# A two-block transformer layer: rounded halves for the sums of squares of the first attention, an input in quarters, and three moved takes and scalings

## The edit

- Sums of squares of the first attention, for heads 1 to 7 of queries and keys and for all 8 head outputs: ScalarE copies the squares into a rounded half SH, VectorE subtracts it into SL, and TensorE sums SH and SL with rounded ones in two matmuls instead of one matmul in full 32 bits. Head 0's queries and keys stay as they were. TensorE's portions of other work around these sums are shifted.
- The input X lands in quarters, the first of them ahead of the first weight tile; TensorE transposes two chunks instead of four before the first product.
- The first bank of the recurrent branch is taken inside the last head of the first attention, and no longer after its end.
- In the window attention ScalarE multiplies the probabilities by the inverse sums, which VectorE did before; VectorE only makes the inverse.
- Some semaphores are merged.

```diff
-            def load_x(half):
...
+            def load_x(part):
+                own = slice(part * 2 * P, (part + 1) * 2 * P)
+                sp.dma_start(XTOK[:, :, own], x[:, own].rearrange("(t p) d -> p t d", p=P)
+                             ).then_inc(S_[f"x_landed{part}"], 16)
+
+            load_x(0)
             load("qkv", 0, 0, cols(w["w_in"], 0))
-            load_x(0)
-            load_x(1)
+            for part in range(1, 4):
+                load_x(part)
...
             def qk_stat1(h, n, side):
-                pe.wait_ge(S_["a_qk_sq"], 2 * h + 1 + side)
-                stat("a", n + side, halves[:], M1["SQ"][:, side, :])
+                if h == 0:
+                    pe.wait_ge(S_["a_qk_sq"], 1 + side)
+                    stat("a", n + side, halves[:], M1["SQ"][:, side, :])
+                    return
+                pe.wait_ge(S_["a_qk_lo"], 6 * h - 1 + side)
+                pe.wait_ge(S_["a_stat_free"], n + side)
+                mm(STAT[:], halvesr[:], M1["SH"][:, side, :], start=True, stop=False)
+                mm(STAT[:], halvesr[:], M1["SL"][:, side, :], start=False, stop=True
+                   ).then_inc(S_["a_stat"], 1)
...
             def out_stat1(h, n):
-                pe.wait_ge(S_["a_o_sq"], h + 1)
-                stat("a", n, ones[:], M1["SQ"][:, 2, :])
+                pe.wait_ge(S_["a_o_sq"], 3 * h + 3)
+                pe.wait_ge(S_["a_stat_free"], n)
+                mm(STAT[:], onesr[:], M1["SH"][:, 0, :], start=True, stop=False)
+                mm(STAT[:], onesr[:], M1["SL"][:, 0, :], start=False, stop=True).then_inc(S_["a_stat"], 1)
...
-            for e in range(4):
+            for e in range(2):
                 x_transposed(e)
...
-                if e < 4:
-                    x_transposed(e + 4)
+                if 1 <= e < 7:
+                    x_transposed(e + 1)
...
+            def square_hi1(h, side):
+                n = 4 * h - 2 + 2 * side
+                act.wait_ge(S_["a_qk_sq"], n + 1)
+                A(M1["SH"][:, side, :], M1["SQ"][:, side, :], ACT.Copy).then_inc(S_["a_qk_sq"], 1)
...
+            def square_lo1(h, side):
+                dve.wait_ge(S_["a_qk_sq"], 4 * h + 2 * side)
+                V.tensor_tensor(M1["SL"][:, side, :], M1["SQ"][:, side, :],
+                                M1["SH"][:, side, :].bitcast(F32), ALU.subtract).then_inc(S_["a_qk_lo"], 1)
...
                 if not last:
                     take_qk1(h + 1, 1)
+                    square_lo1(h + 1, 0)
                 for n in range(4):
                     probs_lo("a", M1, KIND1, h, n)
                     if n == 1 and not last:
+                        square_lo1(h + 1, 1)
                         norm_qk1(h + 1, 3 * h + 2, 0)
                     if n == 1 and h:
                         out_lo1(h - 1)
+                    if n == 1 and last:
+                        own.mark(V.memset(XR[:, 0:3], 0.0))
+                        conv_take(("first", 0, 0))
...
+                def scale_probs(i):
+                    act.wait_ge(S_["f_inverse"], 4 * h + i + 1)
+                    at, wide = KIND_SWA.offset(i), (i + 1 - KIND_SWA.first(i)) * P
+                    for part in range(2):
+                        p = M2["PR"][:, part, at:at + wide]
+                        last = A(p, p, ACT.Copy, scale=RS[:, 2 * i + part:2 * i + part + 1])
+                    last.then_inc(S_["f_probs"], 1)
...
-                    return scale_probs(M2, KIND_SWA, i, two)
+                    return V.reciprocal(RS[:, 2 * i:2 * i + 2], two)
```

More of the change, by code:

```diff
@@ L231, in program @@
         ones = sb("ones", [P, P])
+        onesr = sb("onesr", [P, P], F32R)
+        halvesr = sb("halvesr", [P, P], F32R)
         ABOVER = sb("ABOVER", [P, P], F32R)
@@ L295, in attention_memory @@
             if tag == "a":
-                m["RQ"] = sb(tag + "RQ", [P, 3, S])
+                m["RQ"] = sb(tag + "RQ", [P, 2, S])
                 m["SQ"] = sb(tag + "SQ", [P, 3, S])
@@ L306, in attention_memory @@
                 m["OR"] = sb(tag + "OR", [P, S])
+                m["SH"], m["SL"] = sb(tag + "SH", [P, 2, S], F32R), sb(tag + "SL", [P, 2, S], F32R)
             return m
@@ L436, in _ @@
             sp.dma_start(VROWS[0:r, 0, :], w[name].rearrange("(r c) -> r c", c=P)).then_inc(S_["gain_landed"], 16)
-            def load_x(half):
-                sp.dma_start(XTOK[:, :, half * S:(half + 1) * S],
-                             x[:, half * S:(half + 1) * S].rearrange("(t p) d -> p t d", p=P)
-                             ).then_inc(S_[f"x_landed{half}"], 16)
+            def load_x(part):
[3 more added lines that the diff above has]
+            load_x(0)
             load("qkv", 0, 0, cols(w["w_in"], 0))
-            load_x(0)
-            load_x(1)
+            for part in range(1, 4):
+                load_x(part)
             load("qkv", 0, 1, cols(w["w_in"], D))
@@ L467, in _ @@
             sp.wait_ge(*once("brow_rows"))
-            sp.dma_start(scr, BROW[:]).then_inc(S_["brow_stored"], 16)
-            sp.wait_ge(S_["brow_stored"], 16)
+            sp.dma_start(scr, BROW[:]).then_inc(S_["brow_then_mem"], 16)
+            sp.wait_ge(S_["brow_then_mem"], 16)
             for h in range(2):
@@ L537, in _ @@
                     sp.dma_start(MTOK[:], w["mem_2"].rearrange("(t p) d -> p t d", p=P)
-                                 ).then_inc(S_["mem_landed"], 16)
+                                 ).then_inc(S_["brow_then_mem"], 16)
             for h in range(0, 4):
@@ L588, in clear_keys @@
             def clear_keys(tag, M, zeros):
-                nc.gpsimd.memset(zeros, 0.0).then_inc(S_[tag + "_zeros"], 1)
-                pool.wait_ge(S_[tag + "_zeros"], 1)
+                nc.gpsimd.memset(zeros, 0.0).then_inc(S_["zeros"], 1)
+                pool.wait_ge(S_["zeros"], {"a": 1, "f": 2}[tag])
                 for part in range(2):
@@ L712, in x_transposed @@
             def x_transposed(e):
-                if e % 4 == 0:
-                    pe.wait_ge(S_[f"x_landed{e // 4}"], 16)
+                if e % 2 == 0:
+                    pe.wait_ge(S_[f"x_landed{e // 2}"], 16)
                 if e >= 4:
@@ L789, in attend @@
                 pe.wait_ge(S_[tag + "_qk_hi"], 2 * h + 22 if kind is KIND_SWA else 6 * h + 6)
-                pe.wait_ge(S_[tag + "_qk_lo"], 2 * h + 12 if kind is KIND_SWA else 4 * h + 4)
+                pe.wait_ge(S_[tag + "_qk_lo"], {KIND1: 6 * h + 4, KIND_FOX: 4 * h + 4, KIND_SWA: 2 * h + 12}[kind])
                 for t in range(8):
@@ L805, in attend @@
                     run(steps, share[0][t] if kind is KIND1 else share[0])
-                    if t == 1 and late_stat:
+                    if t == 2 and late_stat:
                         late_stat()
@@ L814, in attend @@
                 if stats:
+                    run(steps, 2)
                     stats(0)
@@ L881, in head1 @@
                 if h == 0:
-                    steps, share = steps0, ((2,) * 8, 18, (4, 4), 3)
+                    steps, share = steps0, ((2,) * 8, 18, (6, 0), 3)
                 elif last:
@@ L886, in head1 @@
                 else:
-                    steps, share = chain(*[from_h("qkv", h + 1, j) for j in range(3)]), ((3,) * 4 + (4,) * 4, 22, (5, 5), 2)
+                    steps, share = chain(*[from_h("qkv", h + 1, j) for j in range(3)]), ((3,) * 4 + (4,) * 4, 22, (8, 0), 2)
                 attend("a", M1, KIND1, h, steps, share,
@@ L1040, in mem_transposed @@
                 if m == 0:
-                    pe.wait_ge(S_["mem_landed"], 16)
+                    pe.wait_ge(S_["brow_then_mem"], 32)
                 if m >= 2:
@@ L1247, in _ @@
                 if e == 3:
-                    act.wait_ge(S_["x_landed0"], 16)
-                    act.wait_ge(S_["x_landed1"], 16)
+                    for part in range(4):
+                        act.wait_ge(S_[f"x_landed{part}"], 16)
                 if e in (3, 4, 5, 7):
@@ L1309, in after @@
                 def after(t):
-                    if t == 1 and h:
-                        rsqrt_stat("a", 3 * h + 1, 1.0 / P, M1["RQ"][:, 2, :])
+                    if t == 2 and h:
+                        rsqrt_stat("a", 3 * h + 1, 1.0 / P, M1["RQ"][:, 0, :])
                     if t == 3 and h:
@@ L1315, in after @@
                         square1(h + 1, 0)
+                        square_hi1(h + 1, 0)
                 exps("a", M1, KIND1, h, v_hi, after)
@@ L1324, in head1 @@
                     if n == 1 and not last:
+                        square_hi1(h + 1, 1)
                         rsqrt_stat("a", 3 * h + 2, 1.0 / 64, M1["RQ"][:, 0, :])
@@ L1330, in head1 @@
                 act.wait_ge(S_["a_out_taken"], h + 2)
+                if h:
+                    act.wait_ge(S_["a_o_sq"], 3 * h)
                 A(M1["SQ"][:, 2, :], M1["OR"][:], ACT.Square).then_inc(S_["a_o_sq"], 1)
+                act.wait_ge(S_["a_o_sq"], 3 * h + 1)
+                A(M1["SH"][:, 0, :], M1["SQ"][:, 2, :], ACT.Copy).then_inc(S_["a_o_sq"], 1)
```

(45 more changed lines are left out.)

## The computation

```python
def rmsnorm(x, g):
    x32 = x.astype(jnp.float32)
    y = x32 * lax.rsqrt(jnp.mean(jnp.square(x32), axis=-1, keepdims=True) + EPS)
    return (y * g.astype(jnp.float32)).astype(x.dtype)

def diff_attention(q, k, v, q_g, k_g, rel_bias, lam, subln_g, lambda_init):
    q = rmsnorm(q, q_g)
    k = rmsnorm(k, k_g)
...
        logits = jnp.where(rel >= 0, logits, -jnp.inf)
        p = jax.nn.softmax(logits, axis=-1)
        attn = p[:, :, 0] - lam * p[:, :, 1]
...
    out = rmsnorm(out, subln_g) * (1.0 - lambda_init)
...
def swa_sink_branch(q, k, v, rel_bias, sink):
...
    m = jnp.maximum(logits.max(axis=-1), sink_l)
    p = jnp.exp(logits - m[..., None])
    denom = p.sum(axis=-1) + jnp.exp(sink_l - m)
    p = p / denom[..., None]
```

## The kernel as it stood

| what | before |
|---|---|
| time, median of 2 runs | 1940.0 us (1939.14 to 1940.87) |
| the profiled execution: time, span | 1940.66 us, 1938.9 us |
| TensorE matmuls (PE) busy | 1902.6 us, 98% of the span |
| VectorE (DVE) busy | 993.8 us, 51% |
| ScalarE (ACT) busy | 520.3 us, 27% |
| GpSimd (POOL) busy | 1273.1 us, 66% |
| chain that ended last | PE 93%, DVE 5%, ACT 1%, issue 1% |
| VectorE, one 128x512 difference into a rounded half (L1860) | 0.69 us |
| ScalarE, one 128x512 copy into a rounded half (L1335) | 0.63 us |
| sums of squares at L746, matmul records | 30 for queries and keys, 16 for outputs, two to a sum |

### One profiled run, no edit

The page is one execution under the profiler, slowest core; times in us unless marked ns, Lnnn a source line. Parts: engine busy times, 40 slices in busy tenths (PEclk is TensorE's granted clock), DMA queues, the critical chain, the costliest instruction groups (busy, mean ns, idle before and its releaser), DMA issues.

```text
span 1938.9 us, 23277 instructions
## 1 busy us (share of the span) xinstructions
PE 1902.6 (98%) x8887; PEld 1570.0 (81%) x8887; DVE 993.8 (51%) x1507; ACT 520.3 (27%) x1037; POOL 1273.1 (66%) x1036
## 2 busy tenths in 40 slices
PE   8999999999999999999999999999999999999997
PEld 6777778888888888888888878888799888888886
DVE  5787768873452213147876784222665652123124
ACT  5666544331121102022345332111322211011012
POOL 5454469887777766677543446777687777677663
PEclk9999999999999999999999999999999999999999
DMA  5222123343333333333322322332533333333321
GB/s 169 76 77 68 47 69 105 93 120 97 94 92 97 98 98 98 98 98 92 83 55 66 87 61 77 98 98 71 151 103 108 94 99 94 97 94 98 98 82 60
DMA packets 341313, 177.38 MB, mean 91 GB/s; under 512 B 14469, under 2 KB 338219, under 8 KB 341204
## 3 DMA queue, kind: packets, MB, share of 16 engines
q1 hardware_dynamic: 338978, 173.14, 31.2%
q10 hardware_dynamic: 2226, 2.76, 0.7%
HBM read 173.75 MB, written 2.13 MB: 91 GB/s over the span
## 4 chain that ended last, share of the span: by engine, by line
PE 93%; DVE 5%; ACT 1%; issue 1%; DMA 0%; DVEq 0%; SPq 0%
PE bank L682 27%; PE bank L678 27%; PE bank L680 27%; PE bank L777 2%; PE bank L800 2%; PE bank L766 1%; PE bank L746 1%; PE bank L1029 1%; PE bank L1031 1%; PE bank L1030 1%; DVE aPR L1790 1%; PE bank L1095 1%; DVE aPR L1788 1%; PE bank L1115 1%; DMA XTOK<-in_x 0%
## 5 line engine op out<-in xcount | busy, mean ns | idle before, releaser
L618 POOL TENSOR_TENSOR WL<-RAW,WH 128x512 fp32r<-128x512 f32 (+2 forms) x662 | 901.6, 1383 | 27.7
L614 POOL TENSOR_SCALAR WH<-RAW 128x1024 fp32r<-128x1024 f32 (+3 forms) x331 | 362.0, 1094 | 608.3 <-PE bank L682 545.7
L678 PE MATMUL bank<-HH,WH 128*128 128x512 f32 x1560 | 617.1, 396 | 4.5 <-DVE XR L1873 4.5
L682 PE MATMUL bank<-HH,WL 128*128 128x512 f32 x1560 | 615.4, 395 | 0.0
L680 PE MATMUL bank<-HL,WH 128*128 128x512 f32 x1560 | 615.4, 394 | 0.0
L678 PEld LDWEIGHTS bank<-HH,WH 128*128 128x128 f32 x1560 | 294.0, 188 | 64.7 <-issue 9.5
L682 PEld LDWEIGHTS bank<-HH,WL 128*128 128x128 f32 x1560 | 293.8, 188 | 61.0 <-issue 3.4
L680 PEld LDWEIGHTS bank<-HL,WH 128*128 128x128 f32 x1560 | 294.0, 188 | 58.8 <-issue 3.1
L1950 DVE TENSOR_TENSOR X<-X,bank 128x512 f32<-128x512 f32 x80 | 55.0, 687 | 209.6 <-PE bank L682 209.6
L678 PE MATMUL bank<-UH,WH 128*128 128x512 f32 x256 | 99.6, 389 | 0.0
L680 PE MATMUL bank<-UL,WH 128*128 128x512 f32 x256 | 99.6, 389 | 0.0
(11 more groups left out here) (401 smaller groups left out, 3087.6 us busy)
## 6 DMA issues: line engine op xcount, KB each, us to landing
RAW<-in_w_in SPq DMA_DIRECT2D x107, 512.0 KB, 3.7
RAW<-in_w_up SPq DMA_DIRECT2D x32, 512.0 KB, 3.9
RAW<-in_w_down SPq DMA_DIRECT2D x32, 512.0 KB, 4.0
RAW<-in_w_ffn_gate SPq DMA_DIRECT2D x22, 512.0 KB, 3.7
RAW<-in_w_ffn_up SPq DMA_DIRECT2D x22, 512.0 KB, 3.7
RAW<-in_w_xkv SPq DMA_DIRECT2D x16, 512.0 KB, 3.8
RAW<-in_w_ffn_down SPq DMA_DIRECT2D x16, 512.0 KB, 4.0
RAW<-in_w_proj_attn SPq DMA_DIRECT2D x8, 512.0 KB, 4.0
```

The lines of the kernel that those rows point to most:

```text
L614: nc.gpsimd.tensor_scalar(WH[:, s, 0:k, :], RAW[:, s, 0:k, :], 1.0, 1.0, ALU.mult, ALU.mult).then_inc(S_[f"hi_made{s}"], 1)
L618: nc.gpsimd.tensor_tensor(WL[:, s, half, :], RAW[:, s, half, :], WH[:, s, half, :].bitcast(F32), ALU.subtract).then_inc(S_[f"unit_cut{s}"], 1)
L678: mm(psum[s][:, 0:n], WH[:, s, k, :], hi(k), start=(k == 0), stop=False)
L682: last = mm(psum[s][:, 0:n], WL[:, s, k, :], hi(k), start=False, stop=(k == tiles - 1))
```

## Measured

The kernel now needs 0.67% more time.

The kernel became slower: 1952.78 us median (1951.61 to 1954.02) against 1939.25 us before (median of the 8 runs beside it), a ratio of 1.0067 with a 95% interval of 1.0057 to 1.0078. That is 13.5 us more, where 14.5 us less had been forecast.

A forecast was written before the change was run, and what follows sets the result against it. The prediction took TensorE, busy for 98% of the span, to bound the kernel. Its terms, 9 (sums) + 2 (start) + 3 (recurrent branch) + 2.5 (window attention) - 2 (new waits) = 14.5 us less, gave 1925.5 us, range 1918 to 1934.

The forecast's parts named there:

- the 2 us counted as a gain at the start: First transposes: they wait 5.5 us for X; half as much data ahead of them should recover about 2 us.
- What leaves its stream counts in full: First attention's heads: TensorE is busy 25.66 of 26 us, so 22 cheaper sums give about 9 us.
- 2 us for new waits: Heads: charge of 2 us in all for waits that the copies and differences on ScalarE and VectorE might add.
- The price of a pair: Sums of squares in the heads: two matmuls of the rounded kind would cost 0.46 us, against 0.86 for a sum before.
- The rival that the prediction named: Heads: copies and differences in series with norms and next scores; seven heads lose about 4 us each, near 1952 us; no own chance.
- 2.0 instead of 2.5: Window attention: its share of the 5.4 us behind row maxima falls when VectorE loses the scalings, 2.5 us gained.
- The 3 that were counted: Start of the recurrent branch: the 4.5 us wait goes, but first gates then wait for the convolution, so 3 us gained.
- 7 net for the halves: Heads: about 9 us from 22 cheaper sums, less 2 us charged for new waits.

The follow-up runs named there:

- the four edited kernels: The changed kernel with transposes four ahead (1939.72 us), with plain sums for queries and keys (1945.19), with both edits (1933.16), with the second low half earlier (1947.32).

## Afterwards

### Why the prediction was wrong

**The main cause.** The kernel became slower because the change that was to start it earlier took away TensorE's lead at the start. The prediction counted there only the wait for X (5.5 us, of which 2 should come back). That wait did shrink, by 2.9 us. But with two transposed chunks ahead of the first product, and then one just before the product that uses it, the products of the six later chunks wait for transpose, high half and low half in series: six waits of 6.6 us in sum, in the profiled execution a clock that fell in the gaps, and the sum of the first norm at 36.5 instead of 26.7 us. With only the four-chunk lead put back, quarters and all else kept, the kernel took 1939.7 instead of 1952.8 us: 13.1 us, nearly the 13.5 by which the kernel had become slower, and 11.2 of them lie at the start. The step that failed is the 2 us counted as a gain at the start: that part of the change was priced by the wait that it aims at, and the loop beside it in the diff, which sets how far ahead TensorE works, was not priced at all. Measured, the start lost 9.8 us.

**Rounded halves.** "What leaves its stream counts in full", 0.40 us for each of 22 sums, with 2 us for new waits: this step failed too, and the sign was wrong for the 14 sums of queries and keys. The load was forecast well: VectorE was to be busy for 22.4 us a head and was for 22.40 in a window of 26. The price of a pair was nearly right (0.46 us for outputs; 0.57 for queries and keys). But a 98% busy TensorE still had one stretch in every head, between the transposes and the third matmul of the values, that was timed by a chain through ScalarE and VectorE: 8.05 us in the kernel before, which TensorE's own work almost filled. Work taken from TensorE in there buys idle time, and the second copy and difference, with the later place of the second sum in TensorE's order, lengthened the chain to 9.26 us (8.50 in the one head where that difference took 0.68 us and not 1.54). With the sums of queries and keys as plain matmuls in their old places again the kernel took 1945.2 us, 7.6 less; with the same instructions in an earlier place it took 1947.3, 5.5 less. The rival that the prediction named, copies and differences in series with the norms, was thus the true one in kind; its price was too high (4 us a head against the 1.2 measured in the chain). That it named 1952 us and the kernel took 1952.8 is chance: it reached this with some 28 us lost in the heads, where 5.8 were lost, and without the 9.8 of the start.

**The recurrent branch and the window attention** came near the forecast: 2.2 us instead of 3, and 2.0 instead of 2.5. At the branch the first gates wait 2.5 us for the convolution, which had been seen coming, so the wait itself gave back 2.0 of its 4.5 us. What the forecast left out is the clock behind it. In the kernel before, matmuls lay 0.43 us apart for 4 us behind that wait, and a window there shows a granted clock of 0.74 (from:to, length, busy us of TensorE's matmuls and weight loads, VectorE, ScalarE and GpSimd, granted clock, DMA share, GB/s):

```profile
247.00:260.00 13.00, 8.47 (x27) 6.56 (x27) 7.36 (x12) 4.50 (x6) 0.00 (x0) 0.74 0.00 0
```

The changed kernel's profiled execution has such a stretch behind its shorter wait, and the four edited kernels have none: in them the branch gained 3.7 us. The 3 that were counted thus lie between the two by luck. In the window attention TensorE's wait for row maxima went from 3.3 to 1.3 us when VectorE lost the scalings.

**The sum.** Forecast: 2 for the start, 7 net for the halves, 3, 2.5. Measured in the traces: -9.8, -5.8, 2.2, 2.0. The kernel became slower mainly at the start, but the forecast missed by about as much in the heads (12.8 us) as at the start (11.8). With the four-chunk lead and the plain sums for queries and keys both put back the kernel took 1933.2 us, 7.0 less than the 1940.2 of the kernel before beside it, so the remaining parts are worth having.

### What to carry to other kernels

When an order of issue changes, count how many steps lie between an operand's making and its use, and hold that lead against the length of the chain that makes it; a shorter first wait is a bad trade for a lost lead. On an engine that is busy for 98%, look inside the repeated stretch for the place where it only just covers a chain on other engines: work saved there bought nothing here, and steps added to that chain cost TensorE time although both other engines had room. Try such a step at an earlier place in the slower engines' order before giving it up.

### What the runs showed of the hardware

VectorE's difference of two SBUF operands took very different times. The view of one tile (aSL) in the kernel after, first the queries' and keys' differences, then the outputs' (count, shortest/median/longest ns, first and last start):

```profile
L1910 DVE TENSOR_TENSOR aSL<-aSQ,aSH x14: 677/1040/1775, 64.1 to 229.9; 128x512 fp32r<-128x512 f32 x14
...
L1905 DVE TENSOR_TENSOR aSL<-aSQ,aSH x8: 679/692/693, 79.6 to 261.9; 128x512 fp32r<-128x512 f32 x8
```

The difference at 176.44 took 1.54 us and began while GpSimd made a low half of weights (174.57 to 177.43); the one at 229.90, with GpSimd idle since 228.7, took 0.68. The outputs' differences took 0.69 each: those of the middle heads started just before GpSimd's low half (186.43 against 186.60 us in one head). While GpSimd made the low half that ended at 177.43, the low halves of the probabilities, which have one operand in PSUM, took 0.58 us each. The Trainium skill says that a VectorE instruction with two SBUF inputs contends with a GpSimd instruction that reads SBUF, and that one of the two is blocked ("SBUF — State Buffer", Who interferes with whom); these lengths agree: the difference of 1.54 us ended 0.55 us behind GpSimd's low half. So the new differences cost up to 1.1 us more than the 0.69 by which they were priced; in the middle heads it was 0.85, in the very place where the chain was tight. In the one head where GpSimd stood idle at that point, the chain took 8.50 instead of 9.26 us. No run here took GpSimd's work away, so this reading rests on the timelines.

The clock did not rise and fall at the same places in executions with the same order, and the same start took 34.17, 36.49 and 38.10 us in three profiled executions. In the last of them, the one with the second low half earlier, the products lay 0.43 us apart until 24.7 us, though the column of the granted clock shows 1.00 there (two products from the timeline, and the window around them):

```profile
20.18 0.63 PE L684 MATMUL bank<-HL,WH 128*128 128x512 f32 x1
20.60 0.63 PE L686 MATMUL bank<-HH,WL 128*128 128x512 f32 x1
18.00:22.00 4.00, 2.39 (x8) 2.02 (x9) 1.35 (x2) 1.72 (x3) 3.83 (x5) 1.00 1.08 324
```

In this case the distance of the matmuls told the clock at the start, and the column did not.
